# Four norms' squares added in pairs by GpSimd ahead of TensorE's sum

**Trace summary.** One profiled execution on the slowest core, in us unless ns is written; L12 is line 12 of the kernel. 1 busy time (PEld: TensorE's weight loads), 2 busy tenths in 40 slices (PEclk: granted clock), 3 DMA queues, 4 the chain that ended last, 5 costly groups with the idle time before them and its releaser, 6 DMA issues.

```text
span 1431.7 us, 21870 instructions
## 1 busy us (share of the span) xinstructions
PE 1405.2 (98%) x8575; PEld 1241.8 (87%) x8575; DVE 1115.7 (78%) x1667; ACT 690.4 (48%) x899; POOL 33.3 (2%) x21
## 2 busy tenths in 40 slices
PE   8999999999999999999999999999999999999997
PEld 7878998888889888888888988888988889888887
DVE  6999766698777887758887879997577678898664
ACT  2322844555434554645553355554454347556442
POOL 0000000000000000000000000000024100000000
PEclk9999999999999999999999999999999999999999
DMA  7444753355775455525558847757554436476451
GB/s 294 140 155 154 261 203 118 118 206 193 259 270 206 170 198 208 185 90 178 200 193 291 289 157 274 268 192 260 200 206 145 169 101 212 169 271 217 139 180 64
DMA packets 60150, 279.31 MB, mean 195 GB/s; under 512 B 6590, under 2 KB 8063, under 8 KB 35232
## 3 DMA queue, kind: packets, MB, share of 16 engines
q1 hardware_dynamic: 56248, 270.69, 53.4%
q10 hardware_dynamic: 3816, 7.45, 1.4%
HBM read 273.89 MB, written 4.19 MB: 194 GB/s over the span
## 4 chain that ended last, share of the span: by engine, by line
PE 74%; DVE 17%; DMA 6%; ACT 1%; issue 1%; DVEq 0%; SPq 0%; ACTq 0%
PE acc L488 33%; PE acc L490 17%; DVE conv L2222 6%; DMA ada_w<-in_ada 5%; DVE wsplit L1789 3%; PE acc L547 3%; PE acc L549 3%; PE acc L548 3%; PE acc L511 2%; PE acc L647 2%; DVE ada_w L2178 2%; PE stat L732 1%; PE acc L651 1%; PE stat L844 1%; PE score L1079 1%
## 5 line engine op out<-in xcount | busy, mean ns | idle before, releaser
L488 PE MATMUL acc<-hA,wsplit 128*128 128x512 f32 x1664 | 586.2, 394 | 4.6 <-DVE tsum L1803 1.9
L1201 ACT ACTIVATE wsplit<-raw 128x2048 fp32r<-128x2048 f32 (+3 forms) x214 | 381.4, 1783 | 194.1 <-PE acc L490 148.3
L1789 DVE TENSOR_TENSOR wsplit<-raw,wsplit 128x2048 fp32r<-128x2048 f32 (+3 forms) x214 | 455.1, 2129 | 19.3 <-ACT wsplit L1201 19.2
L490 PE MATMUL acc<-hA,wsplit 128*128 128x256 f32 x1664 | 468.9, 282 | 0.0
L488 PEld LDWEIGHTS acc<-hA,wsplit 128*128 128x128 f32 x1664 | 312.4, 188 | 75.3 <-DVE tsum L1803 4.3
L490 PEld LDWEIGHTS acc<-hA,wsplit 128*128 128x128 f32 x1664 | 314.4, 189 | 0.4
L488 PE MATMUL acc<-hid,wsplit 128*128 128x512 f32 x648 | 224.9, 392 | 0.0
L490 PE MATMUL acc<-hid,wsplit 128*128 128x256 f32 x648 | 181.1, 280 | 0.0
L1211 ACT ACTIVATE lowp<-acc 128x512 f32<-128x512 f32 (+1 forms) x118 | 69.0, 585 | 200.3 <-PE acc L490 172.3
L488 PEld LDWEIGHTS acc<-hid,wsplit 128*128 128x128 f32 x648 | 121.6, 188 | 26.9
L490 PEld LDWEIGHTS acc<-hid,wsplit 128*128 128x128 f32 x648 | 121.6, 188 | 0.0
(11 more groups left out here) (330 smaller groups left out, 2044.1 us busy)
## 6 DMA issues: line engine op xcount, KB each, us to landing
raw<-in_gu SPq DMA_DIRECT2D x44, 1024.0 KB, 4.9
ada_w<-in_ada SPq DMA_DIRECT2D x144, 256.0 KB, 4.8
raw<-in_up SPq DMA_DIRECT2D x32, 1024.0 KB, 4.9
raw<-in_down SPq DMA_DIRECT2D x32, 1024.0 KB, 5.0
raw<-in_dn SPq DMA_DIRECT2D x32, 704.0 KB, 4.1
raw<-in_pw SPq DMA_DIRECT2D x12, 1024.0 KB, 8.0
raw<-in_memk SPq DMA_DIRECT2D x8, 1024.0 KB, 4.8
raw<-in_memv SPq DMA_DIRECT2D x8, 1024.0 KB, 5.3
```

What stands on the lines that cost most here:

```text
L488: nc.tensor.matmul(dst.rearrange("p (s t) -> p s t", s=2), w, h, start=start, stop=False, skip_group_check=True)
L490: return nc.tensor.matmul(dst[:, 0:T], lo_w, h[:, 0, :], start=False, stop=stop, skip_group_check=True)
L1201: nc.scalar.activation(wsplit[:, slot, 0, 0:elems_of(n)], raw[:, slot, 0:elems_of(n)], ACT.Copy).then_inc(S("w_hi"), 1)
L1789: V.tensor_tensor(wsplit[:, slot, 1, 0:e], raw[:, slot, 0:e], wsplit[:, slot, 0, 0:e].bitcast(F32), ALU.subtract).then_inc(S("w_lo"), 1)
```

**Old kernel.**

| | before |
|---|---|
| time, median of 3 runs | 1435.96 us (1435.69 to 1436.54) |
| span of the profiled execution | 1431.7 us |
| PE (TensorE) busy | 1405.2 us, 98% |
| DVE (VectorE) busy | 1115.7 us, 78% |
| ACT (ScalarE) busy | 690.4 us, 48% |
| POOL (GpSimd) busy | 33.3 us, 2%, 21 instructions |
| L732, the sums of squares on PE | 104 matmul records of 379 ns |
| L1250, squares of a pair on ACT | 28 of 632 ns |
| L1963, addition of two pairs of squares on DVE | 10 of 685 ns |
| TensorE clock granted | 0.998 of full speed |

**Computes.**

```python
def rmsnorm(x, g):
    xf = x.astype(jnp.float32)
    y = xf * lax.rsqrt(jnp.mean(xf * xf, axis=-1, keepdims=True) + RMS_EPS)
    return (y * g.astype(jnp.float32)).astype(x.dtype)

def first_block(...):
    for l in range(DEPTH):
        ...
        x = x + (conformer_conv(h, ...) if l < N_A_LAYERS else fox_attention(h, ...))
        h = rmsnorm(x, norm_mem_g[l])
        x = x + memory_cross_attention(h, mem_n, mem_wq[l], mem_wk[l], mem_wv[l], mem_wo[l])
        h = rmsnorm(x, norm_ff_g[l])
        x = x + sqrelu_mlp(h, ff_w1[l], ff_w2[l])
```

**Patch.** The four norms join the list FOLDED. VectorE's additions stay with the five norms that had them; for the four, GpSimd waits for the squares of pairs 1 and 2 and adds the half `aux[:, 0]` into `aux[:, 1]`. TensorE sums that half and the last pair's, both inside the next stage. ScalarE's squares of pair 2 and of pair 3 wait for an addition on GpSimd, where they waited for a sum on TensorE.

```diff
--- before.py
+++ after.py
@@ -159,7 +159,9 @@
 FOLLOWS = {"pw2": "memq0", "memo0": "ff0", "down0": "fox", "foxo": "memq1", "memo1": "ff1", "down1": "ffa",
            "dn1": "mixn", "out": "ffb", "dn2": "final2"}
 
-FOLDED = ["fox", "ffa", "mixn", "ffb", "final2"]
+FOLDED = ["memq0", "ff0", "fox", "memq1", "ff1", "ffa", "mixn", "ffb", "final2"]
+
+POOL_FOLDED = ["memq0", "ff0", "memq1", "ff1"]
 
 
 def square_at(name, p):
@@ -1953,7 +1955,7 @@
                 def before(c, known):
                     if operand and known >= 1:
                         operand_lo(operand[0], c - 1, operand[1])
-                    if norm_name in FOLDED and known in (2 * st.per_acc, 3 * st.per_acc):
+                    if norm_name in FOLDED and norm_name not in POOL_FOLDED and known in (2 * st.per_acc, 3 * st.per_acc):
                         p = known // st.per_acc - 1
                         wait("norm_sq", PAIRS * norm_index(norm_name) + p + 1)
                         if p == 2:
@@ -2611,9 +2613,21 @@
             def wait(sem, value):
                 pool.wait_ge(S(sem), value)
 
+            def fold_squares(name):
+                for p in (1, 2):
+                    wait("norm_sq", PAIRS * norm_index(name) + p + 1)
+                    if p == 2:
+                        wait("squares_folded", fold_count(name, 1))
+                    G.tensor_tensor(aux[:, 1, :, :], aux[:, 1, :, :], aux[:, 0, :, :],
+                                    ALU.add).then_inc(S("squares_folded"), 1)
+
+            fold_squares("memq0")
+            fold_squares("ff0")
             wait("norm_lo", norm_base("fox") + PAIRS)
             G.memset(negc_row[:], 0.0).then_inc(S("negc_zeroed"), 1)
 
+            fold_squares("memq1")
+            fold_squares("ff1")
             wait("acc_summed", STAGE["incols"].acc_base + 3)
             for i in range(NL + 1):
                 wait("gla_exp", i + 1)
```

**Predicted.** TensorE, busy 98% of the span, was taken to bound the kernel where the change acts. Savings of 1.7 + 1.4 + 1.4 + 0 = 4.5 us gave a forecast of 1431.6 us, range 1429.2 to 1435.0.

**Effect.** Run time went up by 0.59%.

| | before | after |
|---|---|---|
| time, median of 4 runs | 1435.83 us | 1444.21 us (1442.23 to 1446.22) |
| ratio | | 1.0059, 95% interval 1.0047 to 1.0071 |
| span of the profiled execution | 1431.7 us | 1442.7 us |
| PE busy | 1405.2 us | 1406.4 us |
| DVE busy | 1115.7 us | 1124.9 us |

The change made the kernel 8.4 us slower. TensorE has 32 records fewer of sums, as intended, and yet is busy no less. VectorE has the same 1667 instructions and is busy 9.2 us longer. Lines of the kernel after the change have numbers higher by 2 or more: its L490 is L488 of before, L734 is L732, L1862 is L1860.

The account below looks back on a forecast made before the run.

Parts of the forecast that it names:

- TensorE's saving: Four norms: two sums fewer each, 1.73 us; kept 1.7 behind convolution, 1.4 per memory block, 0 behind forget-gate attention.
- the additions on GpSimd are free because GpSimd is idle: Four norms: the additions go to nearly idle GpSimd, 1.6 to 2.4 us each, with no cost counted in the sum.
- contention as the way to the other side: VectorE slows by half during eight 2 us GpSimd additions: 8 us cost, time near 1439; any slower result had chance 0.05.
- discount the saving: Memory-block norms: VectorE has no idle time, so TensorE waits about 0.3 us, leaving 1.4; forget-gate attention counts nothing.
- The size of the counter-case: VectorE slowed by half while GpSimd adds: eight additions of 2 us cost 8 us, ending near 1439 us; slower: 0.05.
- ScalarE should not be held up: Next pair's squares follow 3.6 us or more later in memory blocks, about 3 behind forget-gate attention; additions take 1.6 to 2.4.

Follow-up runs that it names:

- the kernel with four fills: The changed kernel with four GpSimd fills of a 128x1024 tile in place of each addition, squares of pairs 0 and 1 left out: 1434.7 us, ratio 0.9991.

**Why the prediction was wrong.**

The forecast was 1431.6 us, 4.2 us faster; the kernel took 1444.2, 8.4 us slower, and slower had been given a chance of 0.05.

- **TensorE's saving was sized about right.** I worked it out as 1.7 us behind the convolution, 1.4 behind each memory block and nothing behind the forget-gate attention, 4.5 in all. With the additions replaced by a write of one element the kernel took 1431.7 us, ratio 0.9975: 4.1 us saved. Stage by stage the close match is in part luck. In that kernel's trace (counted from 34 us, where it was 0.5 us behind the kernel before) the double sums came 1.7 us earlier behind the convolution, 1.1 and 0.4 behind the memory blocks, and 0.2 later behind the forget-gate attention, where TensorE's clock fell for 3.4 us; that fall cost some 1.6 us and stands in no term of the forecast.
- **The step that failed is that the additions on GpSimd are free because GpSimd is idle.** The main cause of the outcome is that GpSimd and VectorE take turns when GpSimd reads tiles in SBUF and VectorE reads them through two inputs. Each of the eight additions stretched VectorE's next instruction from 0.69 to 1.8 us. Where GpSimd only filled tiles instead of adding, that instruction kept its 0.69 us, and with fills of 1.9 us the kernel took 1431.3 us. The additions cost 12.5 us in all, 1444.2 against 1431.7. I had contention as the way to the other side, at 8 us and a time of 1439, and gave it too little chance. Its 8 us are near the 8.5 measured partly by luck: I had VectorE at half speed through 2 us of each addition, where it stood still for 1.1. The trace of before shows the contention. Of its two groups of equal GpSimd instructions one took 2.36 us and the other 1.60, which I read as a spread. Beside the first instruction of the slower group stands one of VectorE, L2178, that takes 1.80 us, where its median is 0.75:

```profile
1063.50 2.02 POOL L2622 TENSOR_TENSOR qe<-inT,decay 128x512 f32<-128x512 f32 x1 [598.44 <-ACT decay L1704]
1064.27 1.80 DVE L2178 CUSTOM_DVE_ANT_0 ada_w<-ada_w,cact,cols 128x512 f32<-128x512 f32 x1
```

  The Trainium skill says it outright in "SBUF — State Buffer", section "Who interferes with whom": a VectorE instruction with two SBUF inputs contends with a GpSimd instruction that reads SBUF, and not with one that only writes it. Both halves agree with the traces here: 0.69 us became 1.8 beside an addition and stayed 0.68 beside a fill.
- **The cost fell where VectorE sets the pace.** The prediction itself notes that VectorE has no idle time in three of the four residual stages. By the same rows anything that delays VectorE there delays the end. It used that fact to discount the saving, and did not use it to price the cost: the eight stretched instructions come to 8.7 us, and with the clock held up they cost the kernel 8.5.
- **The size of the counter-case was low by the clock.** The longer waits of 2.6, 3.5 and 2.6 us were each followed by some 3.4 us at 1.2 GHz. With filling matmuls in these waits the changed kernel took 1438.6 us, 5.6 us less. The exclusion of 8.5 us and the clock of 5.6 us, less the 1.6 us of clock that the kernel without additions loses itself, make the 12.5.
- **"ScalarE should not be held up" was right, with less room than I thought.** The addition took 3.2 us and not the 1.6 to 2.4 forecast, and no square waited for it. With GpSimd busy for 4.0 us at each step the squares did wait, 3.9 us in two places. That kernel took 1434.7 us, 3.0 more than without additions, but five one-input instructions of VectorE that the longer fills held up, 3.6 us together, are enough for that; a cost of the squares' wait is not shown.
- **VectorE in GpSimd's place would not have saved it.** There the additions cost 0.69 us each, one clock fall remained, and the kernel took 1437.6 us, ratio 1.0014.

What stays open: why TensorE's clock falls at about 10 us in some executions and not in others of the same code, which makes 2 us of difference (measured, not tried); and what makes VectorE's one-input TENSOR_SCALAR give way to a fill where its two-input instructions do not.

**What to carry to other kernels.**

Before work goes to an idle GpSimd, look at what VectorE does at that moment: if it sets the pace there with instructions that read two inputs in SBUF, the time that GpSimd reads is lost to VectorE, here 1.1 us for an addition of 128x512. A saving on the busiest engine ahead of a wait makes the wait longer and may cost its clock; count both before counting the saving. Here the gain lay in making the sum cheaper (fp32r, 0.94 us for 3.45; 1426.8 us against 1435.3 for the whole kernel) and not in moving part of it to another engine.

**What the runs showed of the hardware that I had not expected.**

- GpSimd can be kept out through a whole row of VectorE's back-to-back two-input instructions: one addition of 128x512 that took 1.27 us at its best took 7.7 us during such a row of taps and ended only after it.
- A GpSimd instruction with one input also costs VectorE time: it stretched a tap by up to 0.38 us at 128x512, against 1.08 for two inputs.
- A fill of 128x1024 (0.96 us) stretches none of VectorE's two-input instructions, but it held up a one-input TENSOR_SCALAR of 128x256, from 0.35 us to 0.98 to 1.12, in five places of the kernel with four fills.
- The length of a wait on TensorE did not tell whether its clock would fall. In the residual stages waits of 2.2 to 3.5 us were followed by 1.2 GHz and one of 2.0 was not; at the start of the run a wait of 2.0 us was followed by it (the changed kernel) and one of 3.4 us was not (the kernel without additions). The Trainium skill, "TensorE: Matmul & The Clock Gate", section "What's actually happening", has only two levels for this clock; the 0.57 over 4 us agree with a part at 1.2 GHz and a part at 2.4.
